# Input rows by DMA, gate rows made once, and the mixer's transposes moved into the u and z stage

## What was changed

- The first block's norm gain is loaded once, copied to all 128 partitions by one DMA of GpSimd's queue into a new tile `rows` (1 MB in all), and the layer norm's gain and bias block by block into the same tile (0.5 MB a block). Their spreads and diagonal tiles (4 and 16) go.
- In the output product the gate row of each of the four column blocks is spread once, in the first half, and kept in `rows`; the second half reads it there (8 spreads become 4).
- In the u and z stage the mixed result of the first four blocks goes to a small tile `yrows` and is transposed one block later, between the u and the z product. The other four blocks stay in `wide` and are transposed during the first half of the output product, two groups behind each column block.
- The loops of these stages are cut into parts: u and z 1 + 3 + 1 + 3 iterations, the output product without a loop.

```diff
-SMALLS = [("in_a", 8), ("out_a", 4), ("kv", 8), ("in_b", 96), ("out_b", 4), ("norm_f", 4),
-          ("in_v", 8), ("in_uz", 48), ("out_g", 8), ("uq", 48), ("out_q", 4)]
+SMALLS = [("in_a", 8), ("out_a", 4), ("kv", 8), ("in_b", 96), ("out_b", 4),
+          ("in_v", 8), ("in_uz", 32), ("out_g", 4), ("uq", 48), ("out_q", 4)]
...
+        rows = sb("rows", [P, D])
...
-        diag = [side_flat[:, i * NB:(i + 1) * NB] for i in range(4)]
-        ws_raw, ws, row = side_flat[:, 1024:1280], side_flat[:, 1280:1536], side_flat[:, 1536:2048]
+        diag = [side_flat[:, i * NB:(i + 1) * NB] for i in range(2)]
+        yrows = side_flat[:, 2048:3072].rearrange("p (t n) -> p t n", t=NT)
+        ws_raw, ws = side_flat[:, 1024:1280], side_flat[:, 1280:1536]
...
+            pool.dma_start(rows[:], norm_row.to_broadcast([P, D])).then_inc(row_in, 16)
             with Loop(pool, 8) as j:
 
                 pool.wait_ge(turned, TURN0["yg"])
                 pool.wait_ge(ws_ready, 1 + j)
                 pool.dma_start(ws_raw, spatial[bass.ds(j, 1)].rearrange("u p n -> (u p) n")).then_inc(ws_in, 16)
+
+                pool.wait_ge(row_read, 1 + j)
+                pool.dma_start(rows[:, 0:2 * NB], ln_rows[bass.ds(j, 1)].to_broadcast([P, 2 * NB])).then_inc(row_in, 16)
...
-            for j in range(4):
-                pe.wait_ge(diag_ready, j + 1)
-                spread(SMALL0["norm_f"] + j, j)
...
-            with Loop(pe, 8) as j:
+            def in_uz(j, before):
                 k0 = SMALL0["in_uz"]
                 product("in_uz", 0, xa, bs=2, us=8, j=j)
-                for i in range(2):
-                    pe.wait_ge(diag_ready, 4 + i + 1 + 2 * j)
-                    spread(k0 + i, i, 6, j)
+                if before is not None:
+
+                    k = k0 + 3
+                    pe.wait_ge(small_free[k % 2], small_read(k) + 2 * before)
+                    for i in range(2):
+                        turn(TURN0["yg"] + i, tiles(yrows, 2 * P * i), 2, before)
                 product("in_uz", 1, xa, bs=2, us=8, j=j,
-                        then=lambda q: sum_ada(ADA0["in_uz"], k0 + 2, 1, 6, j) if q == 2 else None)
-
-                pe.wait_ge(small_free[(k0 + 1) % 2], small_read(k0 + 1) + 3 * j)
-                for t in range(NT):
-                    bank = use(k0 + 4 + t, 6, j)
+                        then=lambda q: sum_ada(ADA0["in_uz"], k0, 1, 4, j) if q == 2 else None)
+
+                pe.wait_ge(row_read, 2 + j)
+                for t in range(NT):
+                    bank = use(k0 + 2 + t, 4, j)
                     for i in range(2):
                         last = pe.matmul(bank[:, i * S:(i + 1) * S], ws[:, i * P:(i + 1) * P],
                                          vmix[:, t, bass.ds(NB * j + i * S, S)], start=True, stop=True)
                     last.then_inc(small_done, 1)
+
+            in_uz(0, None)
+            with Loop(pe, 3) as j:
+                in_uz(j + 1, j)
+            in_uz(4, 3)
+            with Loop(pe, 3) as j:
+                in_uz(j + 5, None)
             for half, X in enumerate((xb, xa)):
-
-                k = SMALL0["in_uz"] + 5
-                pe.wait_ge(small_free[k % 2], small_read(k) + 3 * (4 * half + 3))
-                g0, src = TURN0["yg"] + 8 * half, vmix[:, :, D * half:D * (half + 1)]
-                for g in range(2):
-                    turn(g0 + g, tiles(src, 2 * P * g))
-
-                def out_g(j, first):
-                    for i in range(2):
-                        now = first and i == 0
-                        product("out_g", 4 * half + i, X, bs=2, us=8, j=j, first_group=g0 if now else None,
-                                ahead=(g0, src) if now else None)
-                        pe.wait_ge(diag_ready, 20 + 4 * half + i + 1 + 2 * j)
-                        spread(SMALL0["out_g"] + 4 * half + i, i, 2, j)
-
-                peeled(pe, 2, out_g)
+                g0 = TURN0["yg"] + 8 * half
+                for b in range(4):
+                    product("out_g", 4 * half + b, X, first_group=None if b else g0)
+                    if half == 0:
+                        pe.wait_ge(diag_ready, b + 1)
+                        spread(SMALL0["out_g"] + b, b % 2)
+                    if half == 0:
+                        if b == 0:
+
+                            k = SMALL0["in_uz"] + 3
+                            pe.wait_ge(small_free[k % 2], small_read(k) + 14)
+                        for i in range(2):
+                            turn(g0 + 8 + 2 * b + i, tiles(vmix, D + (2 * b + i) * 2 * P))
...
-            k = SMALL0["norm_f"] + 3
-            residual_rms(small_free[(k - 1) % 2], small_read(k - 1), small_free[k % 2], small_read(k))
+            residual_rms(res_normed, 3, res_normed, 4)
...
-            with Loop(act, 8, steps) as j:
+            def in_uz(j, before):
                 par, ps = after("in_uz", 0, us=8, j=j)
 
-                k = SMALL0["in_uz"] + 5
-                act.wait_ge(small_free[k % 2], small_read(k) - 3 + 3 * j)
+                k = SMALL0["in_uz"] + 3
+                act.wait_ge(small_free[k % 2], small_read(k) - 2 + 2 * j)
                 for t in range(NT):
                     act.activation(ubuf[:, t, :], ps[t][:], ACT.Gelu_apprx_tanh).then_inc(bank_free[par], 1)
+                if before is not None:
+                    for i in range(2):
+                        hi_of(TURN0["yg"] + i, lambda cc: chunk(xb, 4 * before + 2 * i + cc), gs=2, j=before)
                 par, ps = after("in_uz", 1, us=8, j=j)
                 for t in range(NT):
                     act.activation(rbuf[:, t, :], ps[t][:], ACT.Silu).then_inc(bank_free[par], 1)
 
-            def copy_row(k0, blocks, ks=0, j=0):
+            in_uz(0, None)
+            with Loop(act, 3, steps) as j:
+                in_uz(j + 1, j)
+            in_uz(4, 3)
+            with Loop(act, 3, steps) as j:
+                in_uz(j + 5, None)
+
+            def copy_row(k0, b, ks=0, j=0):
 
                 act.wait_ge(small_done, k0 + 1 + ks * j)
-                if blocks:
-                    act.wait_ge(res_ready, blocks + ks * j)
-                act.activation(row, small_bank[k0 % 2][:], ACT.Copy).then_inc(small_free[k0 % 2], 1)
+                act.activation(at_(rows, b * NB + ks * NB * j, NB), small_bank[k0 % 2][:], ACT.Copy)\
+                    .then_inc(small_free[k0 % 2], 1)
+
+            act.wait_ge(row_read, 9)
 
             for half in range(2):
-                split_turned(UNIT0["out_g"] + 16 * half, lambda g: hi_of(
-                    TURN0["yg"] + 8 * half + g, lambda cc: chunk((xb, xa)[half], 2 * g + cc)))
-
-                def out_g(j, first):
-                    for b in range(2):
-                        only_split("out_g", 4 * half + b, 8, j, skip=2 * first * (b == 0))
-                        copy_row(SMALL0["out_g"] + 4 * half + b, 4 * half + b, 2, j)
-
-                peeled(act, 2, out_g, steps)
+                for b in range(4):
+                    only_split("out_g", 4 * half + b)
+                    if half == 0:
+                        copy_row(SMALL0["out_g"] + b, b)
+                    if half == 0:
+                        for i in range(2):
+                            g = 8 + 2 * b + i
+                            hi_of(TURN0["yg"] + g, lambda cc: chunk(xa, 2 * (g - 8) + cc))
...
             def add_gated(b0, k, blocks, at, ks=0, j=0):
 
-
-                dve.wait_ge(small_free[k % 2], small_read(k) + ks // 2 * j)
+                if k is not None:
+                    dve.wait_ge(small_free[k % 2], small_read(k) + ks // 2 * j)
                 if blocks:
                     dve.wait_ge(res_ready, blocks + 2 * j)
                 for t in range(NT):
-                    dve.tensor_tensor(rbuf[:, t, :], banks[2 * (b0 % 2) + t][:], row, ALU.mult)\
+                    dve.tensor_tensor(rbuf[:, t, :], banks[2 * (b0 % 2) + t][:], at_(rows, at, NB), ALU.mult)\
                         .then_inc(bank_free[b0 % 2], 1)
                 dve.wait_ge(bank_free[b0 % 2], read_out(b0) + ks * j)
                 for t in range(NT):
@@ -1415,12 +1436,13 @@
                     last = dve.tensor_tensor(cols, cols, rbuf[:, t, :], ALU.add)
                 last.then_inc(res_ready, 1)
 
-            def add_out(half, b, j, skip):
+            def add_out(half, b):
 
                 n = 4 * half + b
-                make_diag(b % 2, lambda c: at_(mod, MOD0["gate0"] + 4 * b + c + 8 * j, 1))
-                after("out_g", n, us=8, j=j, skip=skip)
-                add_gated(BLOCK0["out_g"] + n, SMALL0["out_g"] + n, n, b * NB + 2 * NB * j, 2, j)
+                if half == 0:
+                    make_diag(b % 2, lambda c: mod[:, MOD0["gate0"] + 4 * b + c:MOD0["gate0"] + 4 * b + c + 1])
+                after("out_g", n)
+                add_gated(BLOCK0["out_g"] + n, None if half else SMALL0["out_g"] + b, n, b * NB)
...
-                k = SMALL0["norm_f"] + j
-                dve.wait_ge(small_done, k + 1)
```

(89 more changed lines are left out.)

## The computation

```python
    return rmsnorm(x, norm_f)
...
def gmlp_mixer(h, w_in, ln_g, ln_b, w_s, b_s, w_out):
    B, S, _ = h.shape
    u, v, z = jnp.split(h @ w_in, 3, axis=-1)
    u = jax.nn.gelu(u)
    v = layer_norm(jax.nn.gelu(v), ln_g, ln_b)
    causal = jnp.tril(jnp.ones((CHUNK, CHUNK), dtype=bool))
    ws = jnp.where(causal, w_s, 0.0).astype(v.dtype)
    vc = v.reshape(B, S // CHUNK, CHUNK, GM_GROUPS, GM_GROUP_DIM)
    mixed = jnp.einsum('gts,bnsgc->bntgc', ws, vc) + b_s.T[None, None, :, :, None].astype(v.dtype)
    y = u * mixed.reshape(B, S, GM_WIDTH) * jax.nn.silu(z)
    return y @ w_out
...
        shift, scale, gate = jnp.split(ada_mod(c, ada_w[i], ada_b[i]), 3, axis=-1)
        h = rms_norm(x, norm_g[i]) * (1.0 + scale) + shift
        if i < N_A_LAYERS_2:
            out = gmlp_mixer(h, a_w_in[i], a_ln_g[i], a_ln_b[i], a_w_s[i], a_b_s[i], a_w_out[i])
...
        x = x + gate * out
    return x
```

## Where the time went without the edit

| | before |
|---|---|
| median of 3 runs | 2325.99 us (2325.86 to 2328.1) |
| the profiled execution | 2322.2 us, span 2320.5 us |
| granted TensorE clock, mean | 0.977 |
| TensorE matmul busy | 2185.0 us (94%), 10034 matmuls |
| TensorE weight load busy | 1793.9 us (77%) |
| VectorE busy | 1640.5 us (71%) |
| ScalarE busy | 1098.5 us (47%) |
| DMA | 516.97 MB, mean 223 GB/s |
| chain that ended last | TensorE 66%, VectorE 13%, DMA 11%, ScalarE 4% |

### Profiler output for the unedited kernel

The page is one execution under the profiler, slowest core; times in us unless marked ns, Lnnn a source line. Parts: engine busy times, 40 slices in busy tenths (PEclk is TensorE's granted clock), DMA queues, the critical chain, the costliest instruction groups (busy, mean ns, idle before and its releaser), DMA issues.

```text
span 2320.5 us, 32554 instructions
## 1 busy us (share of the span) xinstructions
PE 2185.0 (94%) x10034; PEld 1793.9 (77%) x10034; DVE 1640.5 (71%) x2625; ACT 1098.5 (47%) x1639; POOL 5.7 (0%) x14
## 2 busy tenths in 40 slices
PE   6999989999999999978899999999999979999998
PEld 5888768887887878756788788888877868777776
DVE  5666677777889898867677778787755575555554
ACT  5444445434444444424544445454433465867732
POOL 0000000000000000000000000000000000000000
PEclk9999989999999999979999999999999989999999
DMA  7877686878866766647588777777744537534333
GB/s 276 271 273 241 231 278 208 276 267 273 273 241 217 244 231 230 215 163 256 169 277 280 267 281 255 270 265 259 273 153 153 189 120 241 172 113 135 118 127 127
DMA packets 141688, 516.97 MB, mean 223 GB/s; under 512 B 15760, under 2 KB 15888, under 8 KB 140848
## 3 DMA queue, kind: packets, MB, share of 16 engines
q1 hardware_dynamic: 140624, 510.71, 64.9%
q10 hardware_dynamic: 544, 4.19, 0.5%
q0 software_dynamic: 448, 1.11, 0.1%
HBM read 511.76 MB, written 4.19 MB: 222 GB/s over the span
## 4 chain that ended last, share of the span: by engine, by line
PE 66%; DVE 13%; DMA 11%; issue 5%; ACT 4%; SPq 1%; DVEq 1%; ACTq 0%
PE bank L406 58%; DMA ada_raw<-ada_units 9%; DVE w_lo L1266 5%; DVE ada_acc L1283 2%; PE bank L424 2%; DMA raw<-units 1%; PE bank L547 1%; PE bank L450 1%; ACT w_hi L803 1%; PE bank L747 1%; PE bank L745 1%; PE bank L443 1%; SPq L313 1%; PE bank L649 1%; DVE rbuf L1389 1%
## 5 line engine op out<-in xcount | busy, mean ns | idle before, releaser
L803 ACT ACTIVATE w_hi<-raw 128x1024 fp32r<-128x1024 f32 (+1 forms) x704 | 733.9, 1050 | 968.1 <-PE bank L406 699.6
L1266 DVE TENSOR_TENSOR w_lo<-raw,w_hi 128x1024 fp32r<-128x1024 f32 (+1 forms) x704 | 827.3, 1207 | 173.1 <-ACT w_hi L803 172.6
L406 PE MATMUL bank<-w_hi,xa_hi 128*128 128x512 f32 x1952 | 780.3, 400 | 9.6 <-DVE w_lo L1266 6.2
L406 PE MATMUL bank<-w_hi,xa_lo 128*128 128x512 f32 x1952 | 763.5, 391 | 0.0
L406 PE MATMUL bank<-w_lo,xa_hi 128*128 128x512 f32 x1952 | 763.1, 391 | 0.0
L1283 DVE SCALAR_TENSOR_TENSOR ada_acc<-ada_raw,silu_c,ada_acc 128x512 f32<-128x512 f32 x451 | 338.4, 750 | 199.9 <-DMA ada_raw<-ada_units 187.8
L406 PEld LDWEIGHTS bank<-w_hi,xa_hi 128*128 128x128 f32 x1952 | 368.7, 189 | 94.2 <-issue 9.7
L406 PEld LDWEIGHTS bank<-w_hi,xa_lo 128*128 128x128 f32 x1952 | 368.2, 189 | 78.8
L406 PEld LDWEIGHTS bank<-w_lo,xa_hi 128*128 128x128 f32 x1952 | 369.0, 189 | 76.7 <-issue 2.6
L406 PE MATMUL bank<-w_hi,xb_hi 128*128 128x512 f32 (+2 forms) x864 | 341.7, 395 | 12.8 <-DVE rbuf L1410 3.7
L406 PE MATMUL bank<-w_lo,xb_hi 128*128 128x512 f32 (+2 forms) x864 | 332.8, 385 | 0.0
(11 more groups left out here) (191 smaller groups left out, 1336.2 us busy)
## 6 DMA issues: line engine op xcount, KB each, us to landing
raw<-units SPq DMA_DIRECT2D x704, 512.0 KB, 5.3
ada_raw<-ada_units SPq DMA_DIRECT2D x258, 512.0 KB, 6.7
res<-x SPq DMA_DIRECT2D x2, 1024.0 KB, 6.9
held<-res ACTq DMA_DIRECT2D x1, 2048.0 KB, 10.7
res<-held ACTq DMA_DIRECT2D x1, 2048.0 KB, 7.7
out<-res SPq DMA_DIRECT2D x4, 512.0 KB, 5.6
side<-spatial POOLq DMA_DIRECT2D x8, 128.0 KB, 5.8
wide<-pools SPq DMA_DIRECT2D x1, 768.0 KB, 13.0
```

Source lines behind the costliest of these rows:

```text
L406: last = pe.matmul(ps[t][:, 0:cols], l, r, start=c == 0 and k == 0, stop=c == CPU * units_of - 1 and k == 2)
L803: act.activation(half_of(w_hi, n0, i), half_of(raw, n0, i), ACT.Copy).then_inc(hi_done, 1)
L1266: dve.tensor_tensor(half_of(w_lo, n0, i), half_of(raw, n0, i), half_of(w_hi, n0, i), ALU.subtract)\
```

## Measured

The kernel now needs 1.4% less time.

| | before | changed |
|---|---|---|
| median | 2325.93 us (4 runs, 2322.23 to 2328.1) | 2292.07 us (4 runs, 2290.92 to 2292.97) |
| ratio | | 0.986, 95% interval 0.9844 to 0.9877 |
| span of the profiled execution | 2320.5 us | 2291.3 us |

The change makes the kernel 33.9 us faster by the medians and 29.2 us by the two profiled executions. The profiled run of before took 2322.2 us, the lowest of its four, which is most of the difference between the two figures. In a later session the same pair gave 2321.89 us (13 runs) and 2295.90 us (4 runs), ratio 0.9878 (0.9842 to 0.9914), 26.0 us.

The account below looks back on a forecast made before the run. The prediction took TensorE to set the pace around the change. Its terms, 9.5 + 7.3 + 6.4 + 3.4 + 1.5 - 3 - 1.5, took 23.6 us off 2326, giving 2302 us, range 2291 to 2315.

Parts of the forecast that it names:

- The term for the spreads in the u and z stage: U and z stage: eight pairs of gain and bias spreads leave TensorE, 13.8 us, of which about 9.5 us was expected.
- the ring of modulation loads: Seen in the v product: a 7.23 us load per pair of units plus VectorE's work, against TensorE's 10.9 us.
- One reason that the forecast gave for the loss: U and z stage: each block's new 0.5 MB row load falls into the ring of modulation loads; no separate size.
- the lower halves of the transposed parts on VectorE: U and z stage: in four blocks this VectorE work falls into the ring of modulation loads; no separate size.
- The starts of the output product: Both halves' starts: with transposes done ahead, waiting and slow clock go, 7.3 us at the first and 6.4 at the second.
- The gate spreads and the end of the output product: Output product: four fewer gate spreads give 3.4 us; a residual norm not waiting for last spread and copy, about 1.5.
- The four spreads of the first block's norm: First block's norm: they lie in a wait on ScalarE and VectorE anyway, so removing them gives nothing.
- Longer chains on ScalarE and VectorE: Between blocks: these chains get longer and cost 1.5 us.
- The start: Kernel start: the 1 MB norm row loads while DMA engines are 0.91 busy, making it 3 us later.
- The forecast's way to a slower kernel: Row loads push the load ring past TensorE's pace, 4 us in each of eight blocks, 8 at the start: 2333 us; slower 0.03.

## Looking back

### Why the prediction was right, and where its terms were off

The forecast was 2302 us in a range of 2291 to 2315, a gain of 23.6 us. Measured were 2292.07 us, 33.9 us faster; the traces showed 29.2, and a later session 26.0. Direction and mechanism held. The size was too low in the first session, where the time came out only 1.1 us above the range's lower end.

**The main cause.** TensorE sets the pace from the v product to the end of the output product, and the change takes work and waits out of its way there: 16 spreads of 0.86 us in the u and z stage (13.8 us), three gate spreads (2.6 us) and, with the fourth, a start of the next stage 0.9 us sooner, and the waiting and slow clock at the two starts of the output product (7.3 and 5.7 us), where the first transposed parts had to come through ScalarE and VectorE. That makes 30.3 us, of which blocks 0 to 4 of the u and z stage took 2.7 back (below); the two stages together went from 601.8 to 573.6 us, 28.2. With the layer norm's spreads put back alone they took 12.3 us longer, with the transposes put back alone 12.3, with both 25.3, and then the whole kernel took 2323.27 us beside 2321.89 for the old one. The transposes themselves cost TensorE 0.87 us a pair in either place; what was gained is that nobody waits for them. In the old kernel's start of the output product TensorE idled 4.9 of 13 us at a mean granted clock of 0.74; in the new one it was busy for all 13 at 1.00.

**The term for the spreads in the u and z stage.** Forecast: 13.8 us less 4.3 that the ring of modulation loads takes back (two buffers of 0.5 MB, each loaded again when VectorE has read it). In the first trace it took back 2.7: block 0 was 1.3 us over what the old block less two spreads makes, blocks 1 to 4 1.3 together, blocks 5 to 7 nothing. In the later session it took back 5.0. The forecast lies between, so this term held. The load it turned on shows in the changed kernel's chain in block 0 (start, us, what):

```profile
1301.66 6.67 DMA ada_raw<-ada_units
...
1308.37 0.76 DVE ada_acc L1304
...
1312.93 7.08 DMA ada_raw<-ada_units
```

and in the waits from 1295 to 1500 us (who waited for whom, us in total, times, longest):

```profile
DVE ada_acc L1304 <- DMA ada_raw<-ada_units: 22.1, 16, 3.2
DVE ada_acc L1302 <- DMA ada_raw<-ada_units: 16.7, 4, 4.9
```

One turn of the ring takes 1312.93 - 1301.66 = 11.3 us for two units, whose matmuls take TensorE 10.9. One reason that the forecast gave for the loss was wrong: with the 0.5 MB row loads of seven blocks taken away, blocks 1 to 3 took 142.6 us instead of 142.8. The other, the lower halves of the transposed parts on VectorE, explains little: with the transposes put back at the output product's starts, blocks 1 to 3 were still about 1 us over three times the 46.24 of an undisturbed block, where the changed kernel's, with transposes, were 1.3 over.

**The starts of the output product.** Forecast 7.3 and 6.4 us. At the first, the time from the last mixing to the first gate spread fell from 34.40 to 23.50 us, which is the wait of 7.4 and 3.5 us of transposes done elsewhere. At the second, the stretch of 18.2 us that the forecast read also held 0.8 us of the first half's last gate spread, which stays, so 5.7 us of it were there to gain; all of it went, as the second half's 384 matmuls follow each other in 87.09 us. The first term held, the second was 0.7 too high.

**The gate spreads and the end of the output product.** Forecast 3.4 us for four gate spreads and 1.5 for a residual norm that no longer waits for the last spread and its copy. The two counted the last spread twice. Three spreads went ahead of the last matmul, 2.6 us; behind it ScalarE began the next stage's sum 1.6 us after the matmuls' end before (1881.32 to 1882.94) and 0.8 after (1854.99 to 1855.75), since ScalarE still makes a weight's high part there, which before ran beside the spread. Together that is 3.5 us where the forecast had 4.9. The four spreads of the first block's norm were forecast to give nothing, and did: from the product's end to the transposes behind the norm 18.9 us passed in both kernels.

**Longer chains on ScalarE and VectorE, the step that failed.** The forecast took 1.5 us off for them. In the output product they cost TensorE nothing: behind the second half's start 384 matmuls ran in 87.09 us, 0.227 each. In the first half each block took 23.53 us, which is 21.8 of matmuls, a spread of 0.86 and two transposed parts of 0.87 together. A reading of why, which no run tested: ScalarE and VectorE come to these copies right behind a block's end, when the next units' weights are already in both buffers.

**The start.** Forecast 3 us lost to the 1 MB norm row; 2.2 us were lost at the first transposes and 1.0 were left when the u and z stage began. The mechanism was right: with the row loaded later the first transposes came back from 20.47 to 17.81 us. The page "DMA: Bandwidth & Descriptors" of the Trainium skill, section "Queues, rings and completion order", says that each DMA engine takes turns between the queues that have work for it. The traces agree in so far as x, issued on another queue than the row, landed after 10.13 us instead of 7.90 while the engines' share stayed at 0.91; the turns themselves no run here shows. But the size was off, because an early lead does not last: of 2.66 us won back at the first matmul 0.81 were left at the end of the first product, and the kernel with the later load took 2292.91 us against 2292.07.

**What the forecast did not have.** 2.0 us of the trace's gain lie behind the change. Most of it is in the latent query stage, in the same code. Its windows before and changed:

```profile
2028.00:2047.00 19.00, 14.89 (x68) 13.63 (x68) 9.16 (x26) 13.11 (x48) 0.00 (x0) 0.82 0.40 130
```

```profile
2001.00:2020.00 19.00, 14.90 (x81) 13.46 (x82) 9.16 (x26) 15.27 (x62) 0.00 (x0) 1.00 0.47 152
```

The same 19 us hold 68 matmuls at a mean clock of 0.82 and 81 at 1.00. That is not the change's doing: in the later session's run of the same changed kernel the stretch had 0.91, and from the next stage's first matmul to the end the eight traces took 420.7 to 425.7 us in the same code, with the changed kernel's 423.0 and the old one's 425.1 among them. And the two profiled executions differ by 29.2 us where the medians differ by 33.9, for the old kernel's runs lay between 2322.23 and 2328.1 us and the profiled one was the lowest.

**The sum.** By the traces the forecast of 23.6 us was 1.6 too low for the spreads, 1.5 for the chains, 2.0 for the start, 2.0 for what lies behind the change and 0.6 for what no term holds, and 2.1 too high for the second start and the last gate spread; that gives the 29.2. Two counting errors so hid a part of the shortfall, which is luck. The forecast's way to a slower kernel, 4 us a block and 8 at the start, sums to 2335 us and not to the 2333 that it named; no block lost 4 us, and the start lost 2.2.

What stays open is where the drift of some 3 us comes from. In code that all these kernels share, the v product took 181.6 to 185.0 us and the one for the first block's keys and values 192.0 to 196.1, both beside the loads of the modulation. No run changed one thing there.

### What to carry to other kernels

Where TensorE is busy without a gap, its small products that only copy a row to all partitions are paid in full: a row that is known beforehand can come by DMA, and one that is computed can be made once and kept. Transposes that open a stage cost more than their own time, because everything they feed waits in a row and the clock falls meanwhile; placed one block earlier, behind work that does not need them, they cost only their own time. Price two parts of a change by the stages in the traces and check their sum with both undone: here each median alone said 18 us, and together they were 25 to 27. Before adding up terms, look whether two of them hold the same instruction.

### What the runs showed of the hardware that was not expected

- A lead at the start of the program ran off while the chain went through loads (one pair of traces): 2.66 us at the first matmul, 1.50 two units later, 0.47 after four, 0.81 at the end of the first product, nothing at the end of the kernel.
- A 0.5 MB load that copies one row of 4 KB to 128 partitions landed in 4.9 us, about as fast as a 0.5 MB load of weights (5.1 us, the median of each).
- The same code behind a short wait of TensorE ran at a mean granted clock of 0.82, 1.00 or 0.91 over the same 19 us, from one execution to the next, and that alone moved the kernel by about 2 us (the stage took 16.6, 14.3 and 15.8 us).
